# Attention scores issued inside the projection tiles, with the causal mask added by a matmul

## The diff under test

The scores are issued through a generator whose steps `tile` runs after each chunk of K: the first two chunks of tile 7 (head 0) or tile 11 (head 1) are left alone, the waits and first matmuls follow the third chunk, and six steps follow chunks 3 to 8. The last 64 keys of each prompt block of 128 queries become a matmul of their own, and a matmul of one row (-1e30 for the first 64 queries, 0 for the others, times ones) is accumulated onto it. `negmax` has no memset any more, and one step of its own ordering fewer: all five maxima follow each other.

```diff
-                st = Steps(dve, dve_mix, v * 21 - 21, 21)
+                st = Steps(dve, dve_mix, v * 19 - 19, 19)
...
                 def negmax(h):
                     dve.wait_ge(scores_done, at(2, h + 1))
                     for m in range(2):
-                        ins = nc.vector.memset(X[4 + m][0:CH, P:P + 4 * CH].rearrange("p (b a k) -> p b a k", b=2, a=2)[:, :, 1, :], -1e30)
-                    st.put(ins)
-                    nc.vector.tensor_reduce(mx[:, 4:5], X[0][:, 0:PAST + TS], AX.X, ALU.max)
-                    st.wait()
-                    for m in range(2):
                         nc.vector.tensor_reduce(mx[:, m:m + 1], X[4 + m][:, 2 * P:3 * P], AX.X, ALU.max)
-                        ins = nc.vector.tensor_reduce(mx[:, 2 + m:3 + m], X[4 + m][:, 0:2 * P], AX.X, ALU.max)
-                    st.put(ins)
+                        nc.vector.tensor_reduce(mx[:, 2 + m:3 + m], X[4 + m][:, 0:2 * P], AX.X, ALU.max)
+                    st.put(nc.vector.tensor_reduce(mx[:, 4:5], X[0][:, 0:PAST + TS], AX.X, ALU.max))
                     st.wait()
...
                 def scores(h):
                     q, k, kc = qr[:, h, :], kr[:, h, :], kcT[:, h, :]
+                    mq = cst[0:1, K_MQ:K_MQ + P]
+                    yield
+                    yield
                     if h == 0:
                         pe.wait_ge(rope_ready, 2 * v)
                         pe.wait_ge(k_copied, at(7, 5))
                     else:
                         pe.wait_ge(att_copied, at(6, 3))
                     for at0, q0, nk in ((0, P, 2 * P), (2 * P, 0, P)):
                         for m in range(2):
                             r = slice(m * DH, (m + 1) * DH)
-                            mm(X[4 + m][:, at0:at0 + nk], q[r, q0:q0 + P], k[r, 0:nk], start=True, stop=True)
+                            mm(X[4 + m][:, at0:at0 + nk - CH], q[r, q0:q0 + P], k[r, 0:nk - CH], start=True, stop=True)
+                        yield
+                        for m in range(2):
+                            r = slice(m * DH, (m + 1) * DH)
+                            mm(X[4 + m][:, at0 + nk - CH:at0 + nk], q[r, q0:q0 + P], k[r, nk - CH:nk], start=True, stop=False)
+                        for m in range(2):
+                            mm(X[4 + m][:, at0 + nk - CH:at0 + nk], mq, cst[0:1, K_ONE:K_ONE + CH], start=False, stop=True)
+                        yield
                     for at0, keys in ((0, kc), (PAST, k[:, TP:T])):
+                        if at0:
+                            yield
                         for m in range(2):
...
                     tile(tb, t, x_hi, x_lo, chunk_wait=(xlo_ready, xc) if t == 0 else None,
-                         between=gla_outputs() if t == 15 else ())
+                         between={7: scores(0), 11: scores(1), 15: gla_outputs()}.get(t, ()))
...
-                    if t in (7, 11):
-                        scores(0 if t == 7 else 1)
```

## The computation

```python
def diff_attend(q, k, v, lam, mask):
    s = jnp.einsum('bqhmd,bkhmd->bhmqk', q.astype(jnp.float32), k.astype(jnp.float32)) * (A_DH ** -0.5)
    if mask is not None:
        s = jnp.where(mask, s, -jnp.inf)
    p = jax.nn.softmax(s, axis=-1)
    a = p[:, :, 0] - lam * p[:, :, 1]
    return jnp.einsum('bhqk,bkhe->bqhe', a, v.astype(jnp.float32)).astype(v.dtype)

def diff_attend_prompt(q, k, v, lam):
    ...
        q_chunk = (i * Q_BLOCK + jnp.arange(Q_BLOCK)) // CHUNK
        mask = k_chunk[None, :] <= q_chunk[:, None]
        return diff_attend(q_blk, k, v, lam, mask)
```

## The kernel as it stood

| | before |
|---|---|
| median of 3 runs | 1575.04 us (1574.56 to 1578.97) |
| profiled execution | 1575.04 us, span 1573.4 us |
| TensorE matmul (PE) busy | 1474.4 us, 94%, 9749 matmul records |
| VectorE (DVE) busy | 873.5 us, 56% |
| ScalarE (ACT) busy | 619.8 us, 39% |
| GpSimd (POOL) busy | 256.9 us, 16% |
| chain that ended last | PE 80%, DMA 5%, POOL 5%, issue 4%, DVE 4% |
| TensorE waiting for `E` from VectorE | 23.5 us in 8 waits, the longest 7.5 us |
| VectorE in the memsets of `negmax` | 4.9 us in 32 |

### Its profile

How to read it: one execution, slowest core, us unless ns; L and a number is a source line. 1 busy time by engine, 2 the same in 40 slices (tenths; PEclk the granted TensorE clock), 3 DMA queues, 4 the chain that set the end, 5 groups by cost and what they waited for, 6 DMA issues and landing times.

```text
span 1573.4 us, 27006 instructions
## 1 busy us (share of the span) xinstructions
PE 1474.4 (94%) x9749; PEld 1394.4 (89%) x9749; DVE 873.5 (56%) x1436; ACT 619.8 (39%) x1028; POOL 256.9 (16%) x295
## 2 busy tenths in 40 slices
PE   3999999999999999999947999999999999999997
PEld 1889889998899999999837998988998999999996
DVE  3564736646556555545435647473665565555454
ACT  2343443343544433333232444344336344333342
POOL 3302103021004000012413020120300050000233
PEclk9998989989799999999968999898998999999998
DMA  4333333546144445444637644455541445454442
GB/s 141 89 108 108 110 102 117 118 84 121 61 157 138 146 148 160 149 140 152 113 54 103 117 105 116 95 106 119 121 124 55 160 134 157 138 159 162 147 147 68
DMA packets 195151, 190.78 MB, mean 121 GB/s; under 512 B 9078, under 2 KB 192188, under 8 KB 195100
## 3 DMA queue, kind: packets, MB, share of 16 engines
q1 hardware_dynamic: 191984, 181.76, 43.9%
q0 software_dynamic: 2688, 7.35, 1.2%
q10 hardware_dynamic: 428, 1.03, 0.2%
HBM read 181.45 MB, written 8.65 MB: 121 GB/s over the span
## 4 chain that ended last, share of the span: by engine, by line
PE 80%; DMA 5%; POOL 5%; issue 4%; DVE 4%; ACT 1%; SPq 1%; DVEq 0%; ACTq 0%; POOLq 0%
PE big L1125 22%; PE big L1126 21%; PE big L1127 21%; DMA w_raw<-in_w_in 5%; PE X L1283 2%; PE X L1246 2%; POOL E L503 2%; PE X L1245 2%; POOL rot L510 1%; PE X L1228 1%; POOL E L504 1%; PE X L1135 1%; PE X L1388 1%; PE X L1164 1%; PE X L1209 1%
## 5 line engine op out<-in xcount | busy, mean ns | idle before, releaser
L1125 PE MATMUL big<-x_hi,w_hi 128*128 128x320 f32 x1984 | 643.4, 324 | 14.5 <-DVE z L869 7.6
L1126 PE MATMUL big<-x_lo,w_hi 128*128 128x320 f32 x1984 | 622.8, 314 | 0.0
L1127 PE MATMUL big<-x_hi,w_lo 128*128 128x320 f32 x1984 | 622.4, 314 | 0.0
L798 DVE TENSOR_TENSOR w_lo<-w_raw,w_hi 128x1024 fp32r<-128x1024 f32 (+1 forms) x330 | 414.5, 1259 | 139.8 <-ACT w_hi L535 139.6
L1125 PEld LDWEIGHTS big<-x_hi,w_hi 128*128 128x128 f32 x1984 | 380.9, 192 | 37.6 <-DVE w_lo L798 11.8
L535 ACT CAST w_hi<-w_raw 128x1024 fp32r<-128x1024 f32 x328 | 330.4, 1036 | 166.7 <-PE big L1127 87.6
L1126 PEld LDWEIGHTS big<-x_lo,w_hi 128*128 128x128 f32 x1984 | 381.9, 193 | 2.9 <-issue 1.4
L1127 PEld LDWEIGHTS big<-x_hi,w_lo 128*128 128x128 f32 x1984 | 381.4, 192 | 0.0
L470 POOL TENSOR_TENSOR sqt<-xT 128x320 f32<-128x320 f32 x56 | 57.4, 1025 | 653.5 <-DVE xT L1078 422.7
L1125 PE MATMUL big<-h_hi,w_hi 128*128 128x320 f32 x352 | 108.6, 309 | 0.0
L1126 PE MATMUL big<-h_lo,w_hi 128*128 128x320 f32 x352 | 108.4, 308 | 0.0
(11 more groups left out here) (209 smaller groups left out, 1860.7 us busy)
## 6 DMA issues: line engine op xcount, KB each, us to landing
w_raw<-in_w_in SPq DMA_DIRECT2D x130, 512.0 KB, 7.9
w_raw<-in_w_f SPq DMA_DIRECT2D x120, 512.0 KB, 4.3
w_raw<-in_w_pb SPq DMA_DIRECT2D x16, 512.0 KB, 4.4
w_raw<-in_w_pa SPq DMA_DIRECT2D x16, 512.0 KB, 4.0
w_raw<-in_w_o SPq DMA_DIRECT2D x16, 512.0 KB, 4.4
w_raw<-in_w_ple_gate SPq DMA_DIRECT2D x16, 512.0 KB, 4.5
w_raw<-in_w_f SPq DMA_DIRECT2D x16, 384.0 KB, 3.4
k_raw<-in_cache_k SPq DMA_DIRECT2D x8, 256.0 KB, 8.8
```

Of the source, the lines that this page charges most:

```text
L798: tt(w_lo[:, t % 4, 0:nk, :], w_raw[:, (t // 2) % 2, 0:nk, (t % 2) * P:(t % 2 + 1) * P], w_hi[:, t % 4, 0:nk, :].bitcast(F32), ALU.subtrac ...
L1125: mm(out, wh, xh[:, k0 + k, :], start=start and k == 0, stop=False)
L1126: mm(out, wh, xl[:, k0 + k, :], start=False, stop=False)
L1127: last = mm(out, wl, xh[:, k0 + k, :], start=False, stop=stop and k == nk - 1)
```

## Timing with the edit

Slower: a run takes 3.1% more time than it did.

| | before | after |
|---|---|---|
| median | 1574.8 us (4 runs) | 1623.03 us (4 runs, 1621.48 to 1630.96) |
| ratio after to before | | 1.031, 95% interval 1.028 to 1.034 |
| profiled execution's span | 1573.4 us | 1626.9 us |
| TensorE busy | 1474.4 us, 9749 matmul records | 1541.7 us, 10005 matmul records (two for each of the 128 added matmuls) |
| VectorE busy | 873.5 us | 870.3 us |

A forecast was written before the change was run, and what follows sets the result against it. TensorE was taken to bound the kernel; added matmuls and bursts make 1.8 to 2.8 us a head, 3 to 11 us for head 0 and 14 to 22 for head 1, taken as 21 us: 1596 us, range 1578 to 1612.

The forecast's parts named there:

- TensorE is the bound: Where the change acts, TensorE's matmuls follow almost without gaps; the only large gap near the scores is 1.95 us, before E's transposes.
- VectorE's saving: The memsets and ordering step that go lie on VectorE after E is made, where nothing TensorE waits for at length hangs.
- Cost of the bursts: Six bursts between chunks instead of one behind the tile: five more changes, about 0.2 us each, 1.0 us a head.
- Cost of the added matmuls: Eight more matmuls of 64 columns a head, four from splitting and four masks: 0.8 to 1.8 us a head.
- Head 1, nothing hides it: Head 1's scores, in tile 11: the added TensorE work shows in full, 14 to 22 us.
- Head 0, hidden by the wait for E: Head 0, tile 7: the wait for E hides up to 1.95 us; net 0.3 to 1.4 us, eight times, 3 to 11 us.
- the wait for the queries: Tile 7, after its third chunk: rotated queries come late, about 0.5 us of new waiting, using some of the wait for E.
- The strongest rival, a held clock behind the wait for E: Closing the idle before E keeps later matmuls at full pace while added ones overlap: perhaps 1569 us; chance of faster 0.13.

## Afterwards

### Why the prediction was wrong

The direction was right, and so was the ground for it: TensorE is the bound, the change gives it more work, and VectorE's saving lies where nothing waits for it (3 us less busy, no gain). The forecast of 1596 us (1578 to 1612) missed 1623 us, and a slowdown of 21 us was 48. The main cause of the 48 us is TensorE itself, in two parts of similar size. Head 1's matmuls take 26.0 us more over 8 iterations (42.0 to 68.0 us from tile 11 to the state sums, 3.05 us in most iterations). Head 0's side, which was to be nearly hidden, takes 20.7 us more (130.9 to 151.6 us from tile 6 to tile 8): there the granted clock falls in the middle of tile 7. With the mask matmuls made of 128 rows instead of one, where the clock held through the scores, the same stretches took 130.6 us.

**Cost of the bursts: mis-sized.** Each more interruption of a tile was priced at 0.2 us. With the scores only put between the chunks (no split, masks by memset), three more bursts cost 0.93 us, 0.31 us each: besides the 0.09 us on the way in, the tile's next matmul starts about 0.1 us later and takes about 0.1 us longer. Five of them are 1.55 us a head instead of 1.0. The Trainium skill, in "TensorEngine Tiling (Array Packing)", Key Properties, states that changing the tiling mode drains the engine. Here matmuls of 64 rows stand between matmuls of 128 rows, and the 0.31 us agree with a drain without showing it by itself.

**Cost of the added matmuls: within its range.** They were put at 0.8 to 1.8 us a head. Split and masks together, in one piece behind the tile, cost 1.60 us: the masks 1.16 us (without the four mask matmuls that stretch fell from 8.30 to 7.14 us), the split the rest. A mask pair took 0.58 us, though, where 0.25 us for a pair of that width was the low end. Both terms make 3.05 to 3.15 us a head where 1.8 to 2.8 were forecast.

**Head 1, nothing hides it: right in kind.** 14 to 22 us were forecast; 26.0 us came, by the two terms above and by one iteration in which the clock fell there too.

**Head 0, hidden by the wait for E: this step failed.** 0.3 to 1.4 us an iteration were forecast, 3 to 11 us in all; 20.7 us came. The hiding itself works: with the scores only put between the chunks, the stretch from tile 6 to the transposes of `E` (the GLA tile that VectorE makes meanwhile, for which TensorE waited 1.95 us) stayed at 10.80 us, and the wait for the queries came as forecast (0.54 us against 0.5). What the sum left out is the clock. By what the same matmuls cost head 1 (3.05 us), the new wait and the old one, the stretch should have grown by 3.05 + 0.54 - 1.95 = 1.64 us in the second iteration, a little over the forecast since the bursts were priced too low; it grew by 2.92, and the matmuls behind the transposes took 5.01 us instead of the 3.35 that they need at full clock. With the mask matmuls made of 128 rows and all else as in the change, these numbers were 1.38 and 3.35 us, the clock stayed at 1.00, and the kernel took 1599 us: 24 us less than the change, of which 0.26 us a head, 4 us in all, is that a mask of 128 rows is itself quicker. That leaves about 20 us for the clock, and for what hangs on it later in the iteration.

**The strongest rival, a held clock behind the wait for E: its mechanism is real.** In the kernel before, the clock fell in that wait or right behind it in six of the eight iterations; in the second one (stretch; length, busy us (records), granted clock, DMA share, GB/s):

```profile
174.70:179.30 4.60, 4.60 (x59) 0.66 0.45 78
```

With the scores only put between the chunks, the matmuls behind the wait took 3.35 us in six of the eight iterations instead of in two, 6.0 us less in all. That pays for most of head 1's three bursts (7.4 us), and the kernel stays where it was (ratio 1.0007) instead of reaching 1569 us. In the full change the fall only moved forward, into tile 7, in seven of the eight iterations.

What brings the fall is settled in part. With one-row masks, the split and six bursts between the chunks, the clock was below 1.00 in 8 of the 16 heads that a kernel computes, and with head 0 begun a chunk later, so that no wait for the queries was left, in 7 of 16. With one of these gone (masks by memset, masks of 128 rows, no split, or all of it in one piece behind the tile) it was 1.00 in all 16. So no single feature does it: in these runs it takes one-row masks, short split matmuls and interruptions together, and even then it does not fall each time. What decides that, and which quantity the chip goes by, is left open.

### What to carry to other kernels

On an engine that is the bound, price a matmul put between others by its surroundings, not by its columns: here an interruption cost 0.31 us, and a mask pair of 64 columns 0.58 us, to save a VectorE memset that nothing waited for. A wait can hide added work and the work still cost time by the clock: here a stretch grew by 2.92 us where the added work, less the wait, accounts for 1.64. So read the granted clock of such a stretch, and take a change of it into the range. Two parts of a change can each be cheap and cost more together: the scores put between the chunks 0.1%, the masks by matmul behind the tile 0.9%, both 3.1%.

### What the runs showed of the hardware that was not expected

The granted clock fell while TensorE was busy without a break, not only behind idle time: with head 0 begun a chunk later, a stretch from tile 11 of one iteration on, with 11.00 us busy of 11.00, began at a full clock and had a mean of 0.74. The kernel before shows it too, where nothing was changed, from tile 12 of its third iteration to the end of the next tile 5 (columns as above):

```profile
294.40:349.10 54.70, 54.70 (x323) 0.91 0.53 109
```

And matmuls of one row were slower than matmuls of 128 rows with the same columns: the mask pair took 0.58 against 0.47 us, from its start to that of the next matmul. The kernel with masks of 128 rows, mostly zeros, took 1599 against 1623 us, most of it by the clock.
